# Feed-forward down projection as a one-level Strassen scheme: seven block products, in four passes over rolling PSUM banks

## The edit

The down projection becomes seven products of a one-level Strassen (Winograd) scheme too. The contraction (22 blocks) is halved into blocks 0 to 10 and 11 to 21 (`KH` = 11), the positions into 0 to 255 and 256 to 511, and the output channels are taken in four pairs of 128 (`m`). Each pair is a pass: seven accumulations over 11 contraction blocks with 256 columns each, in the same rolling banks as before. The weights are stored in another order, so that a pair of slots holds four steps (m, contraction block); 11 pairs of slots (groups `g`) make up the 44 steps. DVE makes the sums of weights per group with `sums` (now also called for j = 22 to 32), and four combinations of the halves of `hid` with `hid_sum`: for blocks 0 to 3 one after each of the tiles 15 to 18, for blocks 4 to 7 and 8 to 10 after the last tile. PE no longer waits for `hid_done`; groups 0, 1 and 2 wait for `dt_ready`, which the last of the four combinations posts. After each pass DVE and ACT add the seven products to two blocks of X (`total`, `kept`), ACT squares them, and DVE adds the squares of blocks 0 to 5 up, so that in this layer PE sums three operands in place of eight. Two slots are released one matmul later than the others in the next layer's first projection.

The diff, without the list of semaphores, the split of `product` into `bank_free` and `product`, and parts of the context:

```diff
+        D3B = cut(7 * 256, 7, 256)
+        D24B = TB.rearrange("p a b c -> p (a b c)")
+        D24A = PJ[:].rearrange("p a b -> p (a b)")[:, NFF * SEQ:NFF * SEQ + 3072].rearrange("p (x a b) -> p x a b", x=3, a=4)
         hid = PJ[:].rearrange("p a b -> p (a b)")[:, 0:NFF * SEQ].rearrange("p (a b) -> p a b", a=NFF)
 
+
+        KH = NFF // 2
+
+        def hid_t(x, i, m):
+
+            if x == 0:
+                return hid[:, i:i + m, 256:512]
+            if i < 4:
+                return D24A[:, x - 1, i:i + m, :]
+            if x == 2:
+                return D3B[:, i - 4:i - 4 + m, :]
+            b0 = (0 if x == 1 else 1792) + (i - 4) * 256
+            return D24B[:, b0:b0 + m * 256].rearrange("p (a b) -> p a b", a=m)
 
...
@@ -665,30 +688,38 @@
                     pe.wait_ge(*n("tb_ready", 2))
                 product(i, 5, SA[:, i % 2, 2], TB[:, 2])
                 product(i, 6, ring[:, sv, 512:1024], TB[:, 3])
-            pe.wait_ge(*n("hid_done"))
-            for p in range(4):
-                put(p)
-
-            def down(s, k, start=False, stop=False):
-                slot(s)
-                for m in range(KD):
-                    ins = mm(PS[m // 2][:, m % 2, :], ring[:, s, m * P:m * P + P], hid[:, k, :], start=start, stop=stop)
-                    if m == 0 or (start and m == 1):
-                        freed(ins, (s - 1 - m) % 4)
-                    if stop and m % 2 == 1:
-                        ins.then_inc(SEMS[f"dve_full{m // 2}"], 1)
-
-            down(2, 0, start=True)
-            down(3, 1)
-            for i in range(4):
-                for k in range(WSLOTS):
-                    down(k, i * 4 + (2 + k))
-            for k in range(WSLOTS):
-                down(k, NFF - 4 + k, stop=(k == 3))
-
-
-            for p in range(4):
-                put(p, False)
+            for g in range(KH):
+                j = NFF + g
+                sa, sv = (FF0 + 2 * j) % WSLOTS, (FF0 + 2 * j + 1) % WSLOTS
+                slot(sa)
+                slot(sv)
+                if g < 3:
+                    pe.wait_ge(*n("dt_ready"))
+                steps = [divmod(4 * g + q, KH) for q in range(4)]
+                over = [(sa - 1) % WSLOTS, (sa - 2) % WSLOTS]
+                for m in sorted({m for m, _ in steps}):
+                    for x in range(7):
+                        if x == 2 and m == steps[0][0]:
+                            pe.wait_ge(*n("sa_ready"))
+                        for q in range(4):
+                            if steps[q][0] != m:
+                                continue
+                            b, w0 = steps[q][1], q * P
+                            left = (ring[:, sa, w0:w0 + P], ring[:, sa, 512 + w0:512 + w0 + P], SA[:, j % 2, 1, w0:w0 + P],
+                                    SA[:, j % 2, 0, w0:w0 + P], SA[:, j % 2, 3, w0:w0 + P], SA[:, j % 2, 2, w0:w0 + P],
+                                    ring[:, sv, 512 + w0:512 + w0 + P])[x]
+                            right = (hid[:, b, 0:256], hid[:, KH + b, 0:256], hid_t(1, b, 1)[:, 0], hid_t(0, b, 1)[:, 0],
+                                     hid[:, KH + b, 256:512], hid_t(2, b, 1)[:, 0], hid_t(3, b, 1)[:, 0])[x]
+                            if b == 0:
+                                bank_free(NFF + m, x)
+                            at = 7 * (NFF + m) + x
+                            ins = mm(PS[at % 8 // 2][:, at % 2, 0:256], left, right, start=(b == 0), stop=(b == KH - 1))
+                            if b == KH - 1:
+                                ins.then_inc(SEMS["ff_p"], 1)
+                            elif over:
+                                freed(ins, over.pop(0))
+            pe.wait_ge(SEMS["ff_u"], 5 * (NFF + 4))
+            pe.wait_ge(SEMS["snap"], 2 * (NFF + 4))
 
             def take(b):
 
...
@@ -701,9 +732,13 @@
 
             for l in range(LAYERS):
                 take(0)
-                for k in range(KD):
-                    pe.wait_ge(*n("sq_ready"))
-                    ins = mm(bank(0), c("ones"), HN[:, k, 0:SEQ], start=(k == 0), stop=(k == KD - 1))
+                for k in range(5 if l == 0 else 0, KD):
+                    if l == 0 and k == 5:
+                        pe.wait_ge(*n("sq_sum"))
+                        n("sq_ready", 6)
+                    else:
+                        pe.wait_ge(*n("sq_ready"))
+                    ins = mm(bank(0), c("ones"), HN[:, k, 0:SEQ], start=(k == (5 if l == 0 else 0)), stop=(k == KD - 1))
                 ins.then_inc(SEMS["ba0"], 1)
                 n("hn_ready", KD)
 
@@ -717,8 +752,8 @@
                         if j == 0:
                             chunk_in(i)
                         ins = mm(bank(b), ring[:, r, i * P:i * P + P], HN[:, i, 0:SEQ], start=(i == 0), stop=(i == KD - 1))
-                        if i == 0:
-                            freed(ins, (r - 1) % WSLOTS)
+                        if i == 0 or (i == 1 and j == 0 and l == 0):
+                            freed(ins, (r - 1 - i) % WSLOTS)
                     if hi == KD:
                         ins.then_inc(SEMS[f"ba{b}"], 1)
 
@@ -1336,6 +1371,8 @@
             act.wait_ge(*n("d_trig_arg"))
             af(COS[:, :], COS[:, :], ACT.Sin)
             af(SIN[:, :], SIN[:, :], ACT.Sin).then_inc(SEMS["d_trig"], 1)
+            kept(NFF, 0)
+            kept(NFF, 3)
 
 
             def full(b):
...
@@ -1350,7 +1387,10 @@
                 log_exp()
                 for k in range(KD):
                     if l == 0:
-                        act.wait_ge(SEMS["x1_ready"], k // 2 + 1)
+                        if k % 2 == 0 and k:
+                            kept(NFF + k // 2, 0)
+                            kept(NFF + k // 2, 3)
+                        act.wait_ge(SEMS["x1_ready"], k + 1)
                     else:
                         act.wait_ge(*n(f"x2_{'eo'[k % 2]}"))
                     af(HN[:, k, 0:SEQ], XK[:, k, :], ACT.Square).then_inc(SEMS["sq_ready"], 1)
...
@@ -1930,6 +1970,20 @@
                 dve.wait_ge(*n("ffg"))
                 link(tt(hid[:, j, :], GL[:, :], BV[:, :], ALU.mult))
 
+            def hid_sum(x, i, m):
+
+                l1, l2 = hid[:, i:i + m, 0:256], hid[:, i:i + m, 256:512]
+                h1, h2 = hid[:, KH + i:KH + i + m, 0:256], hid[:, KH + i:KH + i + m, 256:512]
+                if x == 0:
+                    link(tt(hid_t(2, i, m), h2, l2, ALU.subtract))
+                if x == 1:
+                    link(tt(hid_t(0, i, m), l2, l1, ALU.subtract))
+                if x == 2:
+                    link(tt(hid_t(1, i, m), h2, hid_t(0, i, m), ALU.subtract))
+                if x == 3:
+                    link(tt(hid_t(3, i, m), h1, hid_t(1, i, m), ALU.subtract))
+                    post("dt_ready")
+
             sums(0)
             norm(X[:, :, :], lambda k: v1("g2", k), T)
             lo = [HN[:, 0:4, 14 + 257 * h:271 + 257 * h] for h in range(2)]
...
@@ -1962,15 +2016,20 @@
                 link(stt(CV[:, :], FA[:, 1:513], col("cw1"), CV[:, :], ALU.mult, ALU.add))
                 link(stt(CV[:, :], FA[:, 0:512], col("cw0"), CV[:, :], ALU.mult, ALU.add))
                 post("ffc")
-                if j + 1 < NFF:
-                    sums(j + 1)
+                sums(j + 1)
                 tt(u3, u2, part(5), ALU.add).then_inc(SEMS["ff_u"], 1)
                 join()
                 link(tt(BV[:, 255:512], u3, s5, ALU.add))
                 tt(BV[:, 0:255], u3[:, 2:257], part(6)[:, 2:257], ALU.add).then_inc(SEMS["ff_u"], 1)
                 join()
                 times(j)
-            post("hid_done")
+                if KH + 4 <= j < KH + 8:
+                    hid_sum(j - KH - 4, 0, 4)
+            for x in range(4):
+                hid_sum(x, 4, 4)
+            sums(NFF + 1)
+            for x in range(4):
+                hid_sum(x, 8, 3)
 
             dve.wait_ge(SEMS["pos_in"], 16)
             link(v.tensor_copy(ANG, POS[:, :]))
@@ -1987,12 +2046,45 @@
             post("d_trig_arg")
             dve.wait_ge(*n("d_trig"))
             link(ts(SIN[:, :], SIN[:, :], c("sgn"), None, ALU.mult))
-            for p in range(4):
-                dve.wait_ge(*n(f"dve_full{p}"))
-                x = X[:, 2 * p:2 * p + 2, NMETA:T]
-                tt(x, x, PS[p][:, :, :], ALU.add).then_inc(SEMS["x1_ready"], 1)
-                mark(f"free{p}")
-
+            def total(m):
+
+                def part(x):
+                    at = 7 * (NFF + m) + x
+                    dve.wait_ge(SEMS["ff_p"], at + 1)
+                    return PS[at % 8 // 2][:, at % 2, 0:256]
+
+                s1, s5, u2, u3 = (x[:, 0:256] for x in (SN[:, m % 2, 0], SN[:, m % 2, 1], UU[:, 0], UU[:, 1]))
+                x0, x1 = X[:, 2 * m, NMETA:T], X[:, 2 * m + 1, NMETA:T]
+                dve.wait_ge(*n("snap"))
+                link(tt(x0[:, 0:256], x0[:, 0:256], s1, ALU.add))
+                tt(x0[:, 0:256], x0[:, 0:256], part(1), ALU.add).then_inc(SEMS["ff_u"], 1)
```

(46 more changed lines are left out.)

## What the kernel has to compute

```python
def conv_glu_ffn(h, w_up, conv_w, conv_b, w_down):
    up = h @ w_up
    a, b = up[..., :D_FF], up[..., D_FF:]
    ...
    return (jax.nn.gelu(c) * b) @ w_down        # c: causal convolution of a over 3 positions

h = h + conv_glu_ffn(rmsnorm(h, norm2_g[l]), ...)
```

## Baseline

| | us |
|---|---|
| time, median of 3 runs (lowest to highest) | 1708.13 (1707.27 to 1710.15) |
| time of the profiled execution | 1707.5 |
| its span, first to last instruction | 1705.7 |
| up projection, PE (from L645's first record to its last matmul's end) | 496.71 to about 769.7 |
| down projection, PE (L675) | 771.77 to 923.12 |
| sum of squares, PE (L706) | 924.67 to 931.79 |

### One profiled run, no edit

The page is one execution under the profiler, slowest core; times in us unless marked ns, Lnnn a source line. Parts: engine busy times, 40 slices in busy tenths (PEclk is TensorE's granted clock), DMA queues, the critical chain, the costliest instruction groups (busy, mean ns, idle before and its releaser), DMA issues.

```text
span 1705.7 us, 16217 instructions
## 1 busy us (share of the span) xinstructions
PE 1629.5 (96%) x6364; PEld 1031.9 (60%) x6364; DVE 745.9 (44%) x1267; ACT 421.9 (25%) x823; POOL 116.7 (7%) x82
## 2 busy tenths in 40 slices
PE   7999999999989999999999998999998998999996
PEld 6884677778878888884443434555543434555542
DVE  8537433322137676762002047765303147765302
ACT  3652544430011010101001131242412131242321
POOL 4014000000000000000000050001001050001001
PEclk9999999999999999999999999999999999999998
DMA  5211111322212222222222212112121211111121
GB/s 203 65 38 48 49 49 50 101 90 74 73 39 81 93 83 90 85 89 86 75 74 61 63 37 62 38 50 63 49 63 38 74 37 56 44 50 38 37 74 49
DMA packets 31660, 111.60 MB, mean 65 GB/s; under 512 B 3520, under 2 KB 3776, under 8 KB 31072
## 3 DMA queue, kind: packets, MB, share of 16 engines
q1 hardware_dynamic: 31248, 108.32, 20.4%
q0 software_dynamic: 336, 2.23, 0.4%
HBM read 108.45 MB, written 2.10 MB: 65 GB/s over the span
## 4 chain that ended last, share of the span: by engine, by line
PE 90%; DVE 6%; ACT 2%; issue 1%; ACTq 1%; DMA 0%; POOL 0%; DVEq 0%; SPq 0%
PE PS L719 21%; PE PS L645 16%; PE PS L675 9%; PE PS L1065 6%; PE PS L490 6%; PE PS L390 5%; PE PS L609 3%; PE PS L622 3%; PE PS L466 2%; DVE SC L2035 2%; PE PS L811 2%; PE PS L370 1%; PE PS L768 1%; PE PS L747 1%; PE PS L784 1%; PE PS L742 1%
## 5 line engine op out<-in xcount | busy, mean ns | idle before, releaser
L719 PE MATMUL PS<-HN,ring 128*128 128x512 f32 x896 | 407.8, 605 | 4.9 <-DVE HN L1695 4.9
L719 PEld LDWEIGHTS PS<-HN,ring 128*128 128x128 f32 x896 | 168.9, 193 | 204.6 <-issue 199.7
L675 PE MATMUL PS<-PJ,ring 128*128 128x512 f32 x352 | 151.3, 592 | 1.9 <-DVEq L1679 1.9
L645 PE MATMUL PS<-SC 128*128 128x257 f32 x528 | 123.6, 383 | 2.0 <-issue 2.0
L675 PEld LDWEIGHTS PS<-PJ,ring 128*128 128x128 f32 x352 | 66.8, 190 | 86.0 <-issue 83.7
L1065 PE MATMUL PS<-PJ,ring 128*128 128x512 f32 x256 | 112.1, 592 | 0.0
L645 PEld LDWEIGHTS PS<-SC 128*128 128x128 f32 x528 | 101.3, 192 | 17.3 <-issue 2.4
L490 PE MATMUL PS<-HN,ring 128*128 128x264 f32 x448 | 107.0, 393 | 2.2 <-ACT PJ L1209 2.2
L390 PE MATMUL PS<-HN,ring 128*128 128x264 f32 x448 | 103.3, 391 | 2.5 <-DVE HN L1695 2.5
L390 PEld LDWEIGHTS PS<-HN,ring 128*128 128x128 f32 x448 | 85.6, 192 | 18.6 <-issue 2.9
L490 PEld LDWEIGHTS PS<-HN,ring 128*128 128x128 f32 x448 | 84.1, 192 | 19.7 <-issue 3.7
(11 more groups left out here) (420 smaller groups left out, 2091.6 us busy)
## 6 DMA issues: line engine op xcount, KB each, us to landing
ring<-wst SPq DMA_DIRECT2D x188, 512.0 KB, 3.6
X<-xT SPq DMA_DIRECT2D x16, 264.0 KB, 5.4
V<-small POOLq DMA_DIRECT2D x2, 1024.0 KB, 5.2
outT<-X SPq DMA_DIRECT2D x8, 256.0 KB, 2.1
consts<-cst SPq DMA_DIRECT2D x1, 1291.5 KB, 13.5
V<-s5w SPq DMA_DIRECT2D x1, 1280.0 KB, 10.3
POS<-pos SPq DMA_DIRECT2D x1, 256.0 KB, 13.7
params<-par SPq DMA_DIRECT2D x1, 209.5 KB, 2.6
```

Source lines behind the costliest of these rows:

```text
L645: ins = mm(PS[bnk // 2][:, bnk % 2, 0:257], left[:, b * P:b * P + P], right[:, b, :], start=(b == 0), stop=(b == 3))
L675: ins = mm(PS[m // 2][:, m % 2, :], ring[:, s, m * P:m * P + P], hid[:, k, :], start=start, stop=stop)
L719: ins = mm(bank(b), ring[:, r, i * P:i * P + P], HN[:, i, 0:SEQ], start=(i == 0), stop=(i == KD - 1))
```

## Forecast, written ahead of the run

PE, busy 96% of the span, was taken to bound the kernel. Matmuls 133.1, stall 1.4 and tail 3.7 made 138.2 us against 162.1, 23.9 less: forecast 1684.2 us, range 1680.2 to 1690.2.

## On the chip

The kernel now needs 1.5% less time.

The changed kernel took 1682.39 us (median of four runs, 1677.18 to 1684.14) against 1707.7 of the kernel before on the same chip: a ratio of 0.985, 95% interval 0.9837 to 0.9864, 25.3 us less. Timed a second time it took 1683.66 (1681.02 to 1684.69) against 1706.7, ratio 0.9868, interval 0.9852 to 0.9885. The forecast was 1684.2, its range 1680.2 to 1690.2.

A forecast was written before the change was run, and what follows sets the result against it.

The forecast's parts named there:

- Matmul time: Down projection on PE: 616 records of 256 columns at 0.2161 us, 133.1 us, 18.2 less; weight loads stay hidden.
- The rival "slower": Down projection: weight loads not hidden under 256 columns; slower from 0.039 us exposed per record, 1801 us if whole; chance 0.03.
- The stall in group 2: Down projection, third weight group: PE waits 1.4 us for DVE's sums of weights, bounds 0 and 6.3.
- What I cost at nothing: Five items taken as covered: first combinations, first weight sums, pass boundaries, weight slots, ACT's copies; 0 us.
- Group 0's combinations: Tiles 15 to 18: 1.26 us each, inside DVE's 1.80 us wait for ACT; uncovered, 5.0 us at most.
- The ends of passes: Down projection's pass boundaries: the next pass's products take banks already freed, DVE's additions keep up; no PE wait.
- The rival "no change": Products and DVE do not overlap at pass boundaries: stalls of about 24 us, 6 per pass; 1704 to 1711 us; chance 0.02.
- The tail: From PE's last down-projection matmul to ACT's root: 3.7 us against 8.7, with three sums of squares instead of eight; gain 5.0.
- The sum: Up projection's last product to ACT's root: 133.1 + 1.4 + 3.7 = 138.2 us against 162.1, 23.9 less.
- The clock: Projection behind the norm: lowered PE clock, costing 1.7 us, stays as before; 1.7 either way for the range.

The follow-up runs named there:

- The quarters: Changed kernel with each down-projection matmul split into four of 64 columns, each with its own weight load (2464 records, sums not the reference's): 1819.92 us.

## Afterwards

### Why the prediction was right, step by step

- **Matmul time.** 0.2161 us per record was forecast from the line through 512 and 257 columns; 0.2159 came. The reason that I gave for it was half wrong: I set the load's 0.190 against the stream's 0.216, which leaves a room of 0.03. The quarters show that a load blocks for at most 0.111. The rival "slower" was thus farther off than its price said. The sentence of the Trainium skill (page "TensorE: Matmul & The Clock Gate", section "The mechanism") by which loads overlap running matmuls only across row groups is against this trace in every width tried: with full rows and 128 columns, a load row of 0.192 us and a record every 0.111. The same section also names a load into a background weight buffer as one that goes ahead; no run shows which buffer a load goes to.
- **The stall in group 2.** Forecast 1.35 us, measured 1.39 and 1.37, with the place and the releaser as forecast. Counted from the last product, each DVE step came within 0.3: its last block 4.9 us after the last product (4.9 measured), the combinations for group 1 at 10.0 (10.0), group 2's sums at 28.1 (28.2). Moving the sums proved it.
- **What I cost at nothing.** Group 0's combinations: the wait for ACT fell from 1.80 to 0.65 and the tiles kept their length; without the cover 10.7 us, not the 5.0 that I gave as the most, since PE then waits for DVE's last block too and restarts at the lower clock. The ends of passes: no gap. Without the rolling banks 9.0 us, 5.2 of them waits. The rival "no change" put 6 us at each of four ends; even with nothing rolling the three ends have 5.2 together.
- **The tail.** Forecast 3.7 us; PE's last product ends at 795.63 + 106.55 = 902.18 and the root starts at 905.84: 3.7. That is 5.0 less than before, and undoing DVE's sum of squares gave 4.1 back.
- **The sum.** Forecast 138.2 us, measured 138.53 and 138.52. The rows of the first: 26.93 us to the stall, 1.39 of stall, 106.55 to the last product's end, 3.66 of tail; the 0.3 more than forecast lie in the matmuls (133.48 against 133.1). The stage is 23.6 us shorter, forecast 23.9.
- **The clock.** I took the lowered stretch behind the norm as it was, with 1.7 us either way. It was there in one profile of the changed kernel and not in the other. The first timing came 25.3 us below the kernel before, the second 23.0; the forecast of 23.9 lies between, and the stage's 23.6 says that the difference between the two timings is not the change.

### What to carry to other kernels

A scheme that saves one eighth of the multiplications gives the whole eighth only if the other engines' sums fit into waits that are there already: count them one after another on their engine, from the row that ends last to the moment at which PE asks, and put what PE asks for first ahead of what nobody waits for (here the rotary tables, 1.4 us). When single executions differ by more than the effect, measure the stage between two fixed instructions in the trace: here it repeated to 0.01 us while the whole moved by 4. A saved wait on PE can be worth more than its length, because a longer one can be followed by matmuls at the lower clock (here after 2.90 and after 10.11 us).

### What the runs showed of the hardware

- Weight loads of 128 rows and 128 columns, whose rows in the profile are 0.19 us long, can follow each other every 0.111 us; below 128 columns a matmul with such a load of its own gets no shorter (0.111 us per record at 128 and at 64 columns, 0.216 at 256). With loads of half the rows, or of half the columns, in pairs, 64 columns took 0.056 and 0.030 us per record.
- After a PE pause of 2.90 us the granted clock was 0.50 for 6 us, after one of 10.11 us some 4 us; pauses of 1.39 and 1.47 us left it at 1.00. The same code with the same pause of 2.5 us behind the norm ran once at 1.00 and once at 0.50 for about 2 us, with some 0.8 around it; over all nine profiles with that pause, four had the lower clock behind it.
